# A new order of steps in the DeltaNet stage and in the HGRN and attention stage of a hybrid decoder layer

**Profiler page.** The page is one execution under the profiler, slowest core; times in us unless marked ns, Lnnn a source line. Parts: engine busy times, 40 slices in busy tenths (PEclk is TensorE's granted clock), DMA queues, the critical chain, the costliest instruction groups (busy, mean ns, idle before and its releaser), DMA issues.

```text
span 1619.3 us, 29793 instructions; the slowest of 8 cores (1597.9 to 1619.3 us)
## 1 busy us (share of the span) xinstructions
PE 1433.4 (89%) x12438; PEld 877.6 (54%) x12438; DVE 782.3 (48%) x1248; ACT 715.6 (44%) x1360; POOL 553.2 (34%) x582
## 2 busy tenths in 40 slices
PE   3678887887759888898799999999999999999996
PEld 2457776766637676776444444444444444444542
DVE  3676656666426878665522222258432422423420
ACT  1885656656634686787622222256212112112221
POOL 4434545545344333211133333367222112111102
PEclk9799989989779998998899999999999999999998
DMA  8426554642675444334541121033752432423411
GB/s 182 110 86 86 73 73 73 93 79 46 122 143 160 129 110 126 66 53 79 105 107 31 27 40 21 7 122 120 242 186 78 156 107 106 151 92 117 131 53 46
DMA packets 44887, 159.22 MB, mean 98 GB/s; under 512 B 6444, under 2 KB 7696, under 8 KB 43664
## 3 DMA queue, kind: packets, MB, share of 16 engines
q0 software_dynamic: 31296, 110.49, 32.1%
q1 hardware_dynamic: 13456, 46.82, 8.5%
HBM read 191.34 MB, written 36.36 MB: 141 GB/s over the span
## 4 chain that ended last, share of the span: by engine, by line
PE 70%; ACT 10%; DVE 10%; issue 4%; DMA 3%; POOL 2%; POOLq 0%; DVEq 0%; ACTq 0%
PE psum L106 68%; ACT L116 3%; PE psum L111 2%; ACT glnv L116 1%; ACT mP L116 1%; DVE hth L158 1%; DMA wkv<-w_mem_kv 1%; DVE xs L127 1%; DVE hS L121 1%; DMA decay_h<-gGT 1%; ACT hln L116 1%; DVE gVb L121 1%; DVE gqnT L133 1%; DVE xnT L121 0%; DVE gknT L121 0%
## 5 line engine op out<-in xcount | busy, mean ns | idle before, releaser
L106 PE MATMUL psum<-hnT,wfi 128*128 128x512 bf16 (+1 forms) x1760 | 315.3, 342 | 1.3 <-DMA wfi<-w_ffn_in_h 1.3
L106 PEld LDWEIGHTS psum<-hnT,wfi 128*128 128x128 bf16 x1760 | 147.9, 98 | 166.9 <-DMA wfi<-w_ffn_in_h 1.9
L106 PE MATMUL psum<-xnT,wgate 128*128 128x512 bf16 (+1 forms) x960 | 192.9, 346 | 2.8 <-DVE hln L121 2.1
L116 ACT ACTIVATE fth<-psum 128x512 f32<-128x512 f32 x110 | 57.5, 523 | 233.0 <-PE psum L106 228.7
L116 ACT ACTIVATE mgth<-psum 128x512 f32<-128x512 f32 (+1 forms) x117 | 60.1, 521 | 182.7 <-DVE mgterm L133 107.2
L106 PEld LDWEIGHTS psum<-xnT,wgate 128*128 128x128 bf16 x960 | 83.2, 99 | 96.0 <-issue 5.1
L133 DVE SCALAR_TENSOR_TENSOR fs<-fth,psum 128x512 f32<-128x512 f32 x110 | 65.4, 594 | 142.0 <-ACT fth L116 141.1
L106 PE MATMUL psum<-wfoa,actT 128*128 128x512 bf16 (+1 forms) x578 | 130.3, 379 | 0.0
L101 POOL DMA_DIRECT2D wfi<-w_ffn_in_h x88 | 47.2, 536 | 232.1 <-PE psum L106 228.1
L116 ACT ACT_TABLE_LOAD x75 | 96.2, 1283 | 23.0 <-DVE mgterm L133 10.4
L106 PE MATMUL psum<-xnT,whg 128*128 128x256 bf16 (+1 forms) x864 | 99.9, 275 | 0.2 <-DVE mKcT L138 0.2
(11 more groups left out here) (336 smaller groups left out, 2776.8 us busy)
## 6 DMA issues: line engine op xcount, KB each, us to landing
wfi<-w_ffn_in_h POOLq DMA_DIRECT2D x88, 512.0 KB, 4.2
w_ffn_in_h<-w_ffn_in POOLq DMA_DIRECT2D x22, 512.0 KB, 15.8
xt<-x_prompt SPq DMA_DIRECT2D x16, 512.0 KB, 4.1
oxt<-x_prompt SPq DMA_DIRECT2D x16, 512.0 KB, 3.4
y_prompt<-fyt SPq DMA_DIRECT2D x16, 512.0 KB, 2.7
wgate<-w_in_gates POOLq DMA_DIRECT2D x8, 768.0 KB, 7.0
w_ffn_out_h<-w_ffn_out POOLq DMA_DIRECT2D x22, 256.0 KB, 16.9
wfoa<-w_ffn_out_h POOLq DMA_DIRECT2D x17, 256.0 KB, 5.0
```

The lines of the kernel that those rows point to most:

```text
L106: return self.go(self.h.matmul(out, lhsT=lhsT, rhs=rhs, start=start, stop=stop))
L116: return self.go(self.h.activation(out=out, in_=in_, func=func, **kw))
```

**Timings so far.**

| what | value |
|---|---|
| measured time, median of 3 runs (lowest, highest) | 1620.97 us (1613.07, 1823.41) |
| the profiled execution's own time | 1620.79 us |
| its span on the profiled core | 1619.3 us |
| span of the 8 cores | 1597.9 to 1619.3 us |
| granted TensorE clock of the cores, mean | 0.938 to 0.947 |
| PE busy | 1433.4 us (89%) |
| DVE busy | 782.3 us (48%) |
| ACT busy | 715.6 us (44%), of it 96.2 us in 75 table loads of 1283 ns |
| POOL busy | 553.2 us (34%) |
| chain that ended last, by engine | PE 70%; ACT 10%; DVE 10%; issue 4%; DMA 3%; POOL 2% |

**Task.**

```python
xn = rmsnorm(x, g_pre_mix)
(hg_q, hg_f, hg_i, hg_gate, gdn_qkv, gdn_z, gdn_a, gdn_b, mem_q, gates) = _split_in(xn @ w_in)
f = lb + (1.0 - lb) * sigmoid(hg_f)
o_hg, s_hg_new = hgrn2_chunked(hg_q, 1.0 - f, hg_i, log(f), s_hg)     # S = diag(f) S + k v^T
o_hg = rmsnorm(o_hg, g_hg_out) * silu(hg_gate)
qkv, conv_new = causal_conv(gdn_qkv, conv_buf, w_conv)
gq, gk, gv = split(silu(qkv)); gq = l2norm(gq) * 128 ** -0.5; gk = l2norm(gk)
o_gdn, s_gdn_new = gdn_chunked(gq, gk, gv, beta, glog, s_gdn)         # gated delta rule
o_gdn = rmsnorm(o_gdn, g_gdn_out) * silu(gdn_z)
p = softmax(einsum('bthd,bmhd->bhtm', mq, mem_k) * 128 ** -0.5)
o_mem = einsum('bhtm,bmhd->bthd', p, mem_v)
merged = g_hg * (o_hg @ w_br_hg) + g_gdn * (o_gdn @ w_br_gdn) + g_mem * (o_mem @ w_br_mem)
h = x + rmsnorm(merged @ w_out, g_post_mix)
gate, up = split(rmsnorm(h, g_pre_ffn) @ w_ffn_in)
y = h + rmsnorm((silu(gate) * up) @ w_ffn_out, g_post_ffn)
```

**Change tried.** New nominal times in the four tables, and nothing else: every step does what it did. Where a new time passes that of another step of the same engine, the two change places; a changed release time can also give a PSUM tile another bank. Cut to what is spoken of below:

```diff
 TIMES = {
     "period": 28.0,
...
-    "a": (1.0, 20.9),
-    "a_at": -4.8,
+    "a": (1.0, 16.0),
+    "a_at": -8.9,
...
-    "ge": (-12.1, 7.0, 9.1, 13.8),
+    "ge": (-16.9, -1.1, 1.0, 5.7),
...
-    "he": (6.1, 9.3, 10.0, 11.8),
+    "he": (3.7, 6.9, 7.6, 14.0),
...
-    "x": (7.7, 9.5),
-    "x_at": 230.2,
+    "x": (8.9, 10.7),
+    "x_at": 231.9,
...
 GTIMES = {
     "period": 66.0,
-    "L": (0.0, 5.9, 11.8, 15.8, 19.9, 31.2, 32.5, 36.9, 42.5, 47.2, 54.9, 57.2, 67.1),
-    "R": (67.5, 72.1, 79.8, 92.1, 98.6, 117.3, 123.1, 130.9),
-    "G": (-63.0, -57.6, -50.2),
-    "A": (-72.7, -66.4, -64.4, -62.1, -54.8, -50.8, -50.7, -50.0, -46.7, -35.9, -30.6, -26.8, -21.2),
-    "P": (-19.8, -15.4, -10.8, 0.6),
-    "B": (-91.6, -81.4),
-    "E": (-81.7, -74.7),
-    "W": (495.1, 508.4),
-    "sample_L": 1.1,
-    "sample_R": 1.1,
+    "L": (0.0, 5.9, 11.8, 15.8, 19.9, 31.2, 32.5, 36.9, 42.5, 47.7, 54.9, 57.2, 67.1),
+    "R": (67.5, 73.4, 79.8, 92.1, 98.6, 117.3, 123.1, 130.9),
+    "G": (-63.0, -59.2, -51.5),
+    "A": (-73.3, -66.4, -64.4, -62.1, -55.7, -50.8, -50.7, -50.0, -46.5, -36.1, -31.3, -27.0, -23.3),
+    "P": (-20.2, -15.8, -11.2, 0.2),
+    "B": (-91.4, -81.2),
+    "E": (-80.0, -74.4),
+    "W": (495.1, 509.0),
+    "sample_L": 4.6,
+    "sample_R": -1.4,
...
-    "N": (-5.5, -0.5, 2.9, 6.2, 7.9),
-    "N_at": -117.3,
-    "N_pitch": 10.4,
+    "N": (-5.5, -0.5, 2.2, 6.2, 8.2),
+    "N_at": -113.1,
+    "N_pitch": 12.9,
...
-    "C": (-118.0, -102.2, -76.8, -41.0),
+    "C": (-118.0, -98.3, -76.8, -41.0),
 }
```

**Forecast.** TensorE was taken as nearest its limit but not full, so only short waits could change. 1.3 - 3 - 2 = about -4 us, of which 3 us kept, gave 1618 us, between 1606 and 1630, 0.92 for within 2%.

**Outcome.** New time over old: 0.9954, so close to no change.

The changed kernel's time stands to that of the kernel before as 0.9954 (95% interval 0.9936 to 0.9972): about 7.4 us less on 1617.8 us. In 8 of its 15 executions one die ran at a lower clock; these are left out, and they alone lift the plain median to 1697.87 us. The profiled execution took 1610.02 us, against 1620.79 us before.

The account below looks back on a forecast made before the run.

Parts of the forecast that it names:

- this move and its mechanism: End of the attention stretch: early gate products behind the last HGRN steps fill most of the 2.1 us hln wait; -2 us.
- The step that was wrong: DeltaNet windows: key and value transposes ahead of the last doubling products fill perhaps 3 of 14.7 us waiting for gVb.
- The start: VectorE runs three memsets before scaling the second tile; xnT write and first gate matmuls start some 1.3 us later.
- The two sample norms: ScalarE: DeltaNet norm leaves a tanh pair, HGRN norm enters one; each intrusion costs up to two 1.28 us loads, cancelling.
- The way to the other side: GpSimd masks before key squares and HGRN norm among tanh steps delay ScalarE about 1 us a window each; 1629 us.

**Why the prediction was right about the time, and where its steps missed.**

The time was predicted at 1618 us, about 3 us under the kernel before, with a change within 2% as by far the likeliest; the ratio of 0.9954 is that, a gain of about 7.4 us. That the way was right is in part luck. The sum of +1.3, -3 and -2 us had its largest term with the wrong sign, one term at half its size, and lacked a gain of 2.6 us.

- **The main cause** is the end of the HGRN and attention stage. Moving the first five gate products behind, with nothing else changed, took 4.0 us off the mean span of the cores (1607.2 to 1603.2 us; ratio 0.9979, 0.9964 to 0.9993) and brought the stretch from the last query projection to the merge from 33.3 to 29.4 us. The prediction had this move and its mechanism, a gate product that fills the wait of 2.1 us on the HGRN norm (hln), but priced it at 2 us. The term was mis-sized by half because it took the wait for the whole cost: the wait of 2.06 us and 1.7 us of slower matmuls behind it are 3.8 of the 3.9 us by which the stretch fell. Behind that wait TensorE's granted clock was 0.75, and 24 matmuls took 7.04 us; when the norm on ScalarE alone was put ahead of two tanh, the wait was still 1.57 us, the clock was 1.00 and the same 24 matmuls took 5.35 us, and the stretch was 31.1 us; all 8 cores show the same. The Trainium skill, on the page "TensorE: Matmul & The Clock Gate", section "What's actually happening", says that the clock has two levels, 1.2 and 2.4 GHz, chosen by how busy the engine has been. The trace agrees: 8 matmuls of 512 columns took 3.58 us in a stretch with a granted clock of 0.52, near the lower level, and 1.89 us in one of 1.00, the upper.
- **A gain that the prediction missed.** Moving one step of the sample DeltaNet update from 2.7 to 3.9 alone took 2.6 us off (1607.4 to 1604.8 us; its ratio of 0.9990, 0.9974 to 1.0006, doesn't exclude zero). TensorE had waited 2.65 to 5.48 us (mean of the cores 4.6 us) for svnm, a masked tile of that update, which VectorE makes behind four scans; with the attention scores ahead it waited 0.5 us. Most of the wait was only filled, so the projection behind it came 1.9 us sooner and not 4. The table of waits showed 7.0 us on svnm before, of which one wait alone was 5.5 us, and the prediction had no term for it. These two moves together, 6.6 us, are as much as all tables of the second stage give (6.3 us, ratio 0.9963), each with a standard error of about 1 us.
- **The step that was wrong** is that the key and value transposes, run ahead of the last doubling products, would fill about 3 us of the 14.7 us of waits on gVb. Moved alone they made the kernel 3.3 us slower in mean core span (ratio 1.0016, 1.0001 to 1.0031). Here gVb is a product that VectorE masks and gTn the copy that ScalarE makes next in the same chain of doublings. With the transposes earlier the wait on gVb was 11.0 to 11.3 us, against 12.5 to 12.7 us (means of 8 cores, three and five profiled executions), so 1.4 us were filled and not 3; the wait on gTn was 9.9 to 10.3 us against 8.1 to 9.3 us, which took it all back. The figure of 14.7 us was also that of the core with the most; the mean of the cores was 12.7 us. All new DeltaNet tables together brought nothing that can be measured (ratio 1.0016, 0.9996 to 1.0037), although the profile of the changed kernel had shown 5.7 us there: with unchanged DeltaNet tables the end of that stage scattered from 435.1 to 440.2 us between five executions.
- **The start** was priced rightly and didn't count. With three memsets ahead of the second tile's scale on VectorE, the first gate matmuls came 9.5 us after the landing of the vector rows in place of 8.3 us, 1.2 us later where 1.3 was forecast, on every core. But TensorE's next wait, on the input of the first convolution (gcext), fell from 6.6 to 5.7 us, and this convolution came no later, at 26.8 us after that landing before and 26.6 us after (means of 8 cores).
- **The two sample norms** (of the DeltaNet and of the HGRN sample update, moved among ScalarE's tanh steps) were to cancel in table loads of 1.28 us. They did not quite: the trace after has 73 loads of 1283 ns in place of 75. With the second stage's tables alone it is 73 too, with the gate products or the sample update moved alone 75, so the two loads belong to another move of these tables. The Trainium skill, page "ScalarE: Activation LUTs", section "What ACT_TABLE_LOAD costs", states the same 1283 ns for each. No kernel moved the norms alone. Since the other two moves already make as much as all tables of the second stage, no gain is left that must be theirs, but 1 us would not be seen.
- **The way to the other side**, GpSimd's masks ahead of the key squares, was expected to cost about 1 us a window, and so was the HGRN norm among the tanh steps. Neither showed: the DeltaNet tables, which contain the first, cost 0.9 us in all, inside the scatter, and the second stage's tables, which contain the other, made the kernel faster.

Open are the extra 3.3 us of the transposes alone, which the profiled execution doesn't show, with the question of what gives them back when all DeltaNet tables are changed; and the 1.9 us between the second stage's tables alone and the whole change, which were not timed side by side.

**What to carry to other kernels.**

Price an idle stretch of TensorE together with the matmuls behind it: look at their duration and granted clock, since the wait of 2.1 us here cost another 1.7 us afterwards. Fill a wait with work that needs nothing new only if the next link of the chain isn't just as late; here 1.4 us moved from the wait on gVb to the wait on gTn. The length of a wait isn't what its removal is worth: ask when the tile waited for will come and how much work stands behind it; here a mean wait of 4.6 us was worth about 2. Compare waits as means over the cores, since those on gTn differed by up to 5.6 us between the cores of one execution. When a stage differs by 6 us between two profiles and its cores scatter by as much, run that part alone before explaining it.

**What the runs showed of the hardware that was not expected.**

A wait longer by only 0.5 us (2.06 against 1.57 us, before the same 24 matmuls and after the same products) went with a granted clock of 0.75 against 1.00 and cost 1.7 us more in those matmuls. All 8 cores show it in either kernel. And a product in the same place isn't always at the same clock, even between the cores of one execution: in the kernel before, the 32 matmuls of wmq ahead of the long wait on svnm took 1.95 us on five cores, 2.60 us on one and 3.57 us on two. It made no difference there: the wait behind them was 5.48, 4.08 and 2.65 us, and the product that waited started 9.3 to 9.4 us after the transpose of the attention output on every core.
